# An encoder layer on one core: the first tile of the output projection prepared inside attention, two experts' weights loaded together, and the routing of the last tiles rearranged

**Profile.** How to read it: one execution, slowest core, us unless ns; L and a number is a source line. 1 busy time by engine, 2 the same in 40 slices (tenths; PEclk the granted TensorE clock), 3 DMA queues, 4 the chain that set the end, 5 groups by cost and what they waited for, 6 DMA issues and landing times. The chain is left out here.

```text
span 1246.3 us, 17463 instructions
## 1 busy us (share of the span) xinstructions
PE 1091.4 (88%) x6089; PEld 810.1 (65%) x6089; DVE 653.2 (52%) x1260; ACT 480.6 (39%) x997; POOL 282.6 (23%) x367
## 2 busy tenths in 40 slices
PE   5799999999679999888887999926999999999945
PEld 4688888888446666666666777714766666666622
DVE  2522222222135555566653787773777766676538
ACT  2412222222124444466662322113666555565412
POOL 0100000000014542233332343341222123214113
PEclk8899999999879999999998989956999999999978
DMA  8712222222547232051202211137999999999565
GB/s 255 235 41 87 87 80 73 84 87 78 148 117 256 64 81 64 2 164 63 64 1 73 85 51 68 43 111 249 324 360 374 354 334 348 345 327 317 203 246 192
DMA packets 162943, 203.60 MB, mean 163 GB/s; under 512 B 31473, under 2 KB 132465, under 8 KB 162865
## 3 DMA queue, kind: packets, MB, share of 16 engines
q1 hardware_dynamic: 153072, 184.70, 45.6%
q0 software_dynamic: 9792, 17.88, 3.9%
HBM read 172.25 MB, written 46.02 MB: 175 GB/s over the span
## 5 line engine op out<-in xcount | busy, mean ns | idle before, releaser
L1751 DVE TENSOR_TENSOR wlo<-wgu,whi 128x1024 fp32r<-128x1024 f32 x128 | 150.6, 1220 | 2.7 <-ACT whi L1114 2.3
L1556 DVE TENSOR_REDUCE nmax<-ps 128x1 f32<-128x1024 f32 (+5 forms) x144 | 98.1, 722 | 101.6 <-PE ps L896 93.3
L759 PE MATMUL ps<-w_in_sb,xT 128*128 128x512 f32 (+2 forms) x360 | 133.4, 371 | 8.9 <-DVE w_in_rest L1485 8.9
L759 PE MATMUL ps<-w_in_sb,xTl 128*128 128x512 f32 (+2 forms) x360 | 128.1, 356 | 0.0
L1114 ACT ACTIVATE whi<-wgu 128x1024 fp32r<-128x1024 f32 x128 | 127.9, 1056 | 0.0
L759 PE MATMUL ps<-w_in_rest,xT 128*128 128x512 f32 (+2 forms) x360 | 127.1, 353 | 0.0
L880 PE MATMUL ps<-hk,hq 64*128 64x512 f32 (+4 forms) x416 | 88.6, 528 | 40.0 <-ACT pr L1242 27.1
L1078 PE MATMUL ps<-wdn,hidT 128*128 128x512 f32 x256 | 115.5, 594 | 5.8 <-DVE hidT L1764 5.8
L1242 ACT ACTIVATE pr<-ps,nmax 128x1024 f32<-128x1024 f32 (+5 forms) x144 | 101.7, 712 | 31.0 <-DVE nmax L1556 29.9
L1058 PE MATMUL ps<-whi,hgT 128*128 128x512 f32 x256 | 104.7, 409 | 5.8 <-DVE hgTl L1742 5.8
L1897 POOL TENSOR_TENSOR rsum<-psums,const 128x2 f32<-128x2 f32 (+1 forms) x72 | 56.6, 785 | 230.6 <-ACT pr L1242 230.6
(11 more groups left out here) (198 smaller groups left out, 2107.9 us busy)
## 6 DMA issues: line engine op xcount, KB each, us to landing
wgu<-in_w_exp_gate SPq DMA_DIRECT2D x32, 1024.0 KB, 10.2
wgu<-in_w_exp_up SPq DMA_DIRECT2D x32, 1024.0 KB, 14.1
wdn<-in_w_exp_down SPq DMA_DIRECT2D x32, 1024.0 KB, 13.8
yy<-pair_d SPq DMA_DIRECT2D x8, 1024.0 KB, 12.2
w_in_raw<-in_w_in SPq DMA_DIRECT2D x3, 2048.0 KB, 10.4
x_in<-in_x_prompt SPq DMA_DIRECT2D x8, 512.0 KB, 3.5
w_raw<-in_w_out SPq DMA_DIRECT2D x1, 4096.0 KB, 13.6
xr<-in_x_prompt SPq DMA_DIRECT2D x8, 512.0 KB, 3.5
```

What stands on the lines that cost most here:

```text
L759: mm = pe.matmul(ps[:, bank, 0:n], x[p][:, k, :].bitcast(F32R), w[:, k, c0:c0 + n].bitcast(F32R), start=k == 0 and i == 0, stop=k == KD - ...
L1556: v.tensor_reduce(nmax[a.p][0:R, m:m + 1], sc, AX.X, ALU.max, negate=True).then_inc(S["max_done"], 1)
L1751: v.tensor_tensor(wlo[w][:, k, :].bitcast(F32R), wgu[w][:, k, :], whi[s % 2][:, k, :], ALU.subtract).then_inc(S["wlo_made"], 1)
```

**Starting point.**

| what | value |
|---|---|
| time, median of 3 runs | 1243.88 us (1242.73 to 1248.12) |
| profiled execution: own time, span | 1248.14 us, 1246.3 us |
| TensorE matmul busy | 1091.4 us, 88% of the span |
| VectorE busy | 653.2 us, 52% |
| ScalarE busy | 480.6 us, 39% |
| GpSimd busy | 282.6 us, 23% |
| DMA | 203.60 MB, mean 163 GB/s |

**Computes.**

```python
def block_output(x, mla_o, diff_o, w_out, ln1_g, ln1_b, ln2_g, ln2_b, w_rg, b_rg, w_re, b_re, w_g, w_u, w_d):
    merged = jnp.concatenate([mla_o.reshape(B, S, -1), diff_o.reshape(B, S, -1)], -1)   # diff_o: RMS-normed per head
    a = jnp.einsum('bsm,md->bsd', merged, w_out)
    h = layer_norm(ALPHA * x + a, ln1_g, ln1_b)
    return layer_norm(ALPHA * h + hier_moe(h, w_rg, b_rg, w_re, b_re, w_g, w_u, w_d), ln2_g, ln2_b)

def hier_moe(h, ...):     # top group of 4, then top 2 of its 8 experts; 32 experts in all
    g_logit = t @ w_rg + b_rg; g_idx = argmax(g_logit); g_w = softmax(g_logit)[g_idx]
    e_in = (t @ w_re + b_re)[g_idx]; top_p, top_i = top_k(softmax(e_in), 2); top_p /= sum(top_p)
    hid = silu(t @ w_g[e]) * (t @ w_u[e])
    y = sum over the two experts of g_w * top_p * (hid @ w_d[e])
```

**Modification.** The per-head squares, scaling, transposes, copy and remainder of tile 0, and the squares and scaling of tile 1, are placed into steps of the last attention unit; buffers are re-placed so that they lie over tiles that this unit no longer uses. Expert 3's weights are loaded together with expert 2's, right after the last projection. The logits go to PSUM bank 4 (bank 6 for tile 8) instead of 6, the positions of the last two tiles to bank 5; the projection signals each half; tile 8's projection has tile 7's transposes between its halves, its last addition moves from GpSimd to VectorE, and tile 8's choice comes ahead of tile 7's listing. The zeroing of the gather buffers is left out.

```diff
+END = STEPS - len(ORDER)
+PRE = {END + 2: "squares0", END + 3: "stage0", END + 4: "turn0", END + 5: "squares1", END + 6: "stage1"}
...
         m3 = [region]
+        sqj = place(m3, "sqj", [P, HD, VD])
+        mst = place(m3, "mst", [P, HD * VD])
+        mT, mTl = [], []
+        for p in range(2):
+            mT.append(place(m3, f"mT{p}", [P, KD, P]))
+            mTl.append(place(m3, f"mTl{p}", [P, KD, P]))
         xr = [place(m3, f"xr{p}", [P, D]) for p in range(2)]
...
+        def lg_bank(t):
+            return 6 if isinstance(t, int) and t == NT else 4
+        def pos_bank(t):
+            return 5 if isinstance(t, int) and t >= NT - 2 else 7
...   # SyncE
-            for t in range(6, NT + 1):
+            for t in range(6, NT):
                 body3(t, t % 2)
-            sp.wait_ge(S["op_made"], NT + 1)
+            sp.wait_ge(S["half_made"], 2 * (NT + 1))
             load_expert(2)
+            load_expert(3)
+            body3(NT, NT % 2)
...
                 load_lists(q, 0)
-            load_expert(3)
...   # TensorE, in attention's step2(k)
+                if PRE.get(k) == "turn0":
+                    pe.wait_ge(S["pT_lo"], TURNED[k, 0, 0][1])
+                    mT_of(0, 4)
                 if a.exists:
                     values(a)
...   # TensorE, output projection and routing
+            def project(t, p, half):
+                if half == 0:
+                    pe.wait_ge(S["mTl_made"], t + 1)
+                    need(pe, S["res_done"], 2 * (t - 1))
...
+                mm.then_inc(S["half_made"], 1)
...
                 pe.wait_ge(S["h_done"], t + 1)
-                need(pe, S["shift_done"], t)
+                need(pe, S["rows_done"], t - 1)
...
             def body3(t, p):
+                if isinstance(t, int) and t == NT:
+                    project(t, p, 0)
+                    hT_of(t - 1, 1 - p)
+                    project(t, p, 1)
+                    positions(t - 2, p)
+                    route(t - 1, 1 - p)
+                    return
...
-            pe.wait_ge(S["om_done"], STEPS_M)
-            pe.wait_ge(S["od_done"], STEPS - STEPS_M)
+            for name, n in zip(("pT_lo", "pT_hi"), turned(STEPS - 1)):
+                need(pe, S[name], n)
+            mT_of(1)
+            pe.wait_ge(S["exp_done"], 2 * STEPS)
             pe.wait_ge(S["wo_lo"], KD)
-            for t in range(-3, 2):
+            for t in range(2):
...   # ScalarE, in attention's step2(k)
+                if PRE.get(k) == "squares0":
+                    act.wait_ge(S["o_made"], STEPS - len(ORDER))
+                    act.wait_ge(S["od_done"], k - STEPS_M)
+                    head_squares(0, 0)
+                if PRE.get(k) == "turn0":
+                    mT_copy(0, 0, 4)
+                if PRE.get(k) == "squares1":
+                    act.wait_ge(S["od_done"], k - 1 - STEPS_M)
+                    head_squares(1, 1)
...   # VectorE, in attention's step2(k)
+                if PRE.get(k) == "stage0":
+                    stage(0, 0)
+                if PRE.get(k) == "turn0":
+                    rest_of_mT(0, 0, 4)
+                if PRE.get(k) == "stage1":
+                    stage(1, 1)
...   # VectorE, layer norm and routing
                 for half in range(2):
                     c = slice(512 * half, 512 * (half + 1))
+                    ve_.wait_ge(S["half_made"], 2 * t + half + 1)
+                    v.scalar_tensor_tensor(out=r1[p][0:R, c], in0=xr[p][0:R, c], scalar=ALPHA, in1=ps[0:R, 2 * p + half, :],
+                                           op0=ALU.mult, op1=ALU.add).then_inc(S["res_done"], 1)
+                    ve_.wait_ge(S["res_done"], 2 * t + half + 1)
                     ch.inc(v.bn_stats(bst[p][0:R, half, :], r1[p][0:R, 512 * half:512 * (half + 1)]))
...
+                if isinstance(t, int) and t == NT:
+                    ve_.wait_ge(S["ln_mul"], t + 1)
+                    v.tensor_tensor(xr[p][0:R, :], r1[p][0:R, :], b1b[0:R, :], ALU.add).then_inc(S["h_done"], 1)
...
             def body3(t, p):
+                if isinstance(t, int) and t > NT:
+                    if t == NT + 1:
+                        choose(t - 1, 1 - p)
+                    list_rows(t - 2, p)
+                    return
...   # GpSimd
             for n in range(STEPS):
                 sums(Step(n))
+                if PRE.get(n - 3) in ("squares0", "squares1"):
+                    head_rms(*((0, 0) if PRE[n - 3] == "squares0" else (1, 1)))
...
-                if t == NT:
-                    po.wait_ge(S["op_made"], NT + 1)
-                    for k in range(AHEAD):
-                        ins = g.memset(hg[k][:], 0.0)
-                    ins.then_inc(S["hg_zero"], 1)
...
-            po.wait_ge(S["hg_zero"], 1)
+            po.wait_ge(S["half_made"], 2 * (NT + 1))
```

More of the change, by code:

```diff
@@ L287, in build @@
         m2 = [region]
-        hq = [place(m2, f"hq{p}", [P, TOK]) for p in range(2)]
-        hk = [place(m2, f"hk{p}", [P, KEYS]) for p in range(2)]
-        hv = [place(m2, f"hv{p}", [P, 11, VD]) for p in range(2)]
+        hq, hk, hv = [], [], []
+        for p in range(2):
+            hq.append(place(m2, f"hq{p}", [P, TOK]))
+            hk.append(place(m2, f"hk{p}", [P, KEYS]))
+            hv.append(place(m2, f"hv{p}", [P, 11, VD]))
         pr = [[place(m2, f"pr{p}{m}", [P, SEQ]) for m in range(2)] for p in range(2)]
@@ L306, in build @@
         m3 = [region]
+        sqj = place(m3, "sqj", [P, HD, VD])
+        mst = place(m3, "mst", [P, HD * VD])
+        mT, mTl = [], []
+        for p in range(2):
+            mT.append(place(m3, f"mT{p}", [P, KD, P]))
+            mTl.append(place(m3, f"mTl{p}", [P, KD, P]))
         xr = [place(m3, f"xr{p}", [P, D]) for p in range(2)]
-        mT = [place(m3, f"mT{p}", [P, KD, P]) for p in range(2)]
-        mTl = [place(m3, f"mTl{p}", [P, KD, P]) for p in range(2)]
         r1 = [place(m3, f"r1{p}", [P, D]) for p in range(2)]
         hT = place(m3, "hT", [P, KD, P])
-        mst = place(m3, "mst", [P, HD * VD])
-        sqj = place(m3, "sqj", [P, HD, VD])
         g1b, b1b = place(m3, "g1b", [P, D]), place(m3, "b1b", [P, D])
@@ L395, in build @@
             s_made max_done exp_done mix_done t_lo t_hi pT_lo pT_hi o_made om_done od_done r_done rt_copied kpe_in
-            wo_in wo_hi wo_lo mTl_made ph3_in sub_in hsq_done hrs_done md_done mT_made mT_copied op_made res_done ln_stat ln_rstd
+            wo_in wo_hi wo_lo mTl_made ph3_in sub_in hsq_done hrs_done md_done mT_made mT_copied half_made res_done ln_stat ln_rstd
             ln_mul h_done hT_made hT_copied lg_made shift_done exp3_done picks_done hm_done ent_free
             pre_made rows_done cnt_made swp_done
-            hg_zero hgT_made hgT_copied hgTl_made whi_made wlo_made gu_made silu_done hid_done hidT_made hidT_copied dn_made
+            hgT_made hgT_copied hgTl_made whi_made wlo_made gu_made silu_done hid_done hidT_made hidT_copied dn_made
             y_lo y_hi fstat frstd fmul fmean fin_done f_out sum_made sum_read ln2_in""".split()
@@ L904, in turn_p @@
                     pe.wait_ge(S["exp_done"], 2 * a.n + m + 1)
+                if a.n == END + 6 and half == 0:
+                    pe.wait_ge(S["mTl_made"], 1)
                 if BANK_BEFORE[a.n, m, half] is not None:
@@ L956, in step2, with mT_of @@
                     scores(d)
+            def mT_of(t, bank=5):
+                pe.wait_ge(S["md_done"], t + 1)
+                need(pe, S["mTl_made"], t)
+                for k in range(HD):
+                    mm = turn(bank, k * P, mst[:, k * P:(k + 1) * P], P, P)
+                mm.then_inc(S["mT_made"], 1)
             pe.wait_ge(S["qT_copied"], NT + 1)
@@ L963, in _ @@
                 step2(k)
[L967 to L984, removed]
+            def project(t, p, half):
+                if half == 0:
+                    pe.wait_ge(S["mTl_made"], t + 1)
+                    need(pe, S["res_done"], 2 * (t - 1))
+                for k in range(KD):
+                    cols = slice(512 * half, 512 * (half + 1))
+                    for n, (m, w) in enumerate(((mT, w_o), (mT, w_ol), (mTl, w_o))):
+                        mm = pe.matmul(ps[:, 2 * p + half, :], m[p][:, k, :].bitcast(F32R), w[:, k, cols].bitcast(F32R),
+                                       start=k == 0 and n == 0, stop=k == KD - 1 and n == 2)
+                mm.then_inc(S["half_made"], 1)
             def hT_of(t, p):
                 R = rows_of(t)
+                if isinstance(t, int) and t == 0:
+                    pe.wait_ge(S["od_done"], STEPS - STEPS_M)
                 pe.wait_ge(S["h_done"], t + 1)
-                need(pe, S["shift_done"], t)
+                need(pe, S["rows_done"], t - 1)
                 for k in range(KD):
@@ L999, in route @@
                 pe.wait_ge(S["hT_copied"], t + 1)
+                need(pe, S["shift_done"], t) if lg_bank(t) == 4 else pe.wait_ge(S["hT_copied"], NT + 1)
                 if isinstance(t, int) and t == 0:
@@ L1002, in route @@
```

(74 more changed lines are left out.)

**Estimate beforehand.** Around the change, the kernel was taken as bound by two handovers with TensorE nearly idle, and between them by TensorE itself. Savings of 8.6 + 6 = 14.6 us off 1243.9 gave about 1229.5 us, range 1220 to 1239.

**Effect.** Faster: a run takes 1.1% less time than it did.

The changed kernel takes 1230.81 us (median of four runs, 1229.9 to 1234.03) against 1244.62 us: a ratio of 0.989 (95% interval 0.9861 to 0.992), 13.8 us less. The time lies in the range given, 1.3 us above the forecast. The profiled execution took 1229.9 us, its span is 1228.1 us; that of before, with a span of 1246.3 us, was the slowest of its four runs, so the two spans differ by 18.2 us, more than the medians do.

What follows compares the result with a forecast made beforehand.

Steps and rivals of the forecast that it cites:

- Its own terms: The two forecast savings: net 8.6 us at the end of attention and 6 us at the end of routing.
- The first handover: End of attention to end of first output projection: 22.7 us becomes 12.1, less 2 us charged, net 8.6 us.
- The charge: Attention's last unit: 2 us charged for steps stretched by the added ScalarE and VectorE work.
- The full clock behind it: First output projection: 48 matmuls at the full-clock spacing of 0.233 us, 11.2 us, instead of starting at half clock.
- The last scatter: End of routing: VectorE's chain about 5 us shorter, but GpSimd scatters tile after tile, so 3 us counted.
- The wait of the last tile's transposes: End of routing: 9.99 us wait for the choice of the tile before, to be taken away by own banks.
- The gather: First expert's rows: no longer beside 3 MB of weights, they should land about 3 us sooner.
- the tail's sum: End of routing: 3 us at the last scatter and about 3 us at the gather, together 6 us.
- The pass-through: Expert stage: TensorE is busy throughout, so an earlier start should pass to the end.
- The way to a slower time: Early expert loads delay list scatters and h's store, attention stalls 6.5 us: about 1250 us; slower by over 0.5% 0.03.

**Why the prediction was right in its sum, and which terms were off.**

The measured gain is 13.8 us (1244.62 to 1230.81) and, in a second comparison, 15.0 us (1247.13 to 1232.16). Its main cause is the removal of idle time of TensorE at two handovers. In two pairs of profiles the handover from attention to the output projection fell by 9.36 us each time (11.65 to 2.29 and 11.66 to 2.30), for 1.6 us that attention's last unit grew; the tail from the last projection's end to the first expert's rows fell by 6.72 and 5.84 us. That makes 14.5 and 13.6 us. Beside these, the projection stage between the two was 2.5 us shorter in one pair and 2.2 us longer in the other, and the last unit began 1.8 and 2.9 us sooner; these two differ between profiles of one program as well.

That both handovers count is shown by runs: with the preparation of the first tiles alone taken out of the changed kernel it took 1238.56 us, with expert 3's weights alone loaded behind the lists again 1234.68, and with TensorE alone held for 11.73 us ahead of the first projection 1244.42, 12.3 us above the same kernel without the wait. Without the preparation the rest of the change still took 6.1 us off (1244.65 to 1238.56). The new banks, the new order of the last two tiles, the moved addition and the zeroing left out were not tried one by one.

That the forecast of about 1229.5 us came within 1.3 us is in part luck. Its own terms, 8.6 and 6 us off 1243.9, give 1229.3. The same two steps come to 9.6 and 6.7 us in the first pair of profiles, 16.3 in all and 2.5 more than the median gain: the terms missed by about 1 us each, and the projection stage did not keep its lead in every run.

**The first handover: right in kind, 1.0 us too small.** The prediction counted 22.7 us from attention's last matmuls to the end of the first projection, set 12.1 us in its place, and charged 2 us for stretched steps: 8.6 us net. The traces show 11.5 us in place of the 12.1 (653.76 to 665.23), as the transposes ahead of the projection cost 0.2 us and not 0.9, and the last unit grew by 1.60 us (34.51 to 36.11). From that unit's start the first projection ends 9.6 us earlier. The charge was nearly right: of ScalarE's 3.2 and VectorE's 1.8 us more busy time (20.88 to 24.06, 21.23 to 23.02) most fell into idle time. TensorE's own busy time in the unit grew by 0.5 us (28.61 to 29.10), its idle time by 1.1.

**The full clock behind it: counted as kept, and not shown to be.** About 2 us of that step were half-clock matmuls (0.63 us each up to 667 us) that now take 0.39 to 0.48. They do run at full clock, but the projection stage, 143.12 and 143.20 us long before, took 140.62 and 145.39 in two profiles of the same changed kernel, at granted clocks of 0.94 and 0.91: half-clock stretches come later in it, at varying places. Without this part the handover is worth 7.8 us (9.36 less 1.60).

**The last scatter: mis-sized, 4.1 us instead of 3, and only half of the shorter chain for the reason given.** The prediction had VectorE's chain from the last projection's end to the last list shortened by about 5 us by choosing the last tile's experts before listing the tile ahead. It became 6.05 us shorter (27.84 to 21.79). The trace of before shows three pieces that are gone after:

```profile
812.99 2.33 DVE L1682 SCALAR_TENSOR_TENSOR gates<-exped,gates 128x1 f32<-128x1 f32 x1
...
825.32 3.65 POOL L1938 MEMSET hg<- 128x1024 f32 x4 [4.84 <-DMA list_d<-entry,row]
826.02 0.19 DVE L1694 SCALAR_TENSOR_TENSOR where<-ps,const 128x32 f32<-128x32 f32 x1 [3.30 <-PE ps L1011]
...
826.76 0.42 DVE L1698 CAST row<-rowf 128x2 uint32<-128x2 f32 x1
...
828.16 0.83 DVE L1654 TENSOR_SCALAR ohg<-wgt,top 64x4 f32<-64x4 f32 x1
```

VectorE's 3.30 us of waiting for the list positions of tile 7, which stood behind tile 8's transposes on TensorE, is gone with the new order and the banks. Another 2.2 us is a small operation that lasted as long as GpSimd's addition beside it (2.33 us, 0.16 after the addition moved to VectorE), and 0.9 us two small ones beside GpSimd's zeroing (0.42 and 0.83 us, 0.17 and 0.22 without it); the prediction had put these at nothing. The moved addition itself, 1.22 us on VectorE, was made up by the projection's signal at each half, by which the layer norm ahead of it was done 1.2 us sooner. As forecast, not all of it came through: GpSimd waited 2.11 us for the scatter before to land, a wait that was hidden before, so that the last scatter began 2.86 us after its list and not 0.88. So 4.07 us arrived (28.72 to 24.65).

The wait of the last tile's transposes, which own banks were to take away, fell from 9.99 us, for the choice of tile 7, to 6.62 us, for the listing of tile 6: that step came true in part. What is left of it cost nothing here: the logits behind these transposes were done at 807.25, and VectorE came to them at 807.61.

**The gather: mis-sized, 4.0 us instead of 3.** It takes 4.21 us where it took 8.25 beside 3 MB of weights; with that load alone put back it took 8.19 us again, and the kernel 2.5 to 3.9 us more.

**A term that was missing: 1.4 us lost between the last scatter and the lists' load.** The last tile's two scatter issues took 1.78 and 1.95 us instead of 0.93 and 1.38, and from the first of them to the loading of the lists 5.15 us passed instead of 3.71. The early loads are not the reason: with expert 3's put back behind the lists the issues took 1.79 and 1.95 us. Both issues now begin while VectorE subtracts two tiles, as only the second did before; the last section shows what goes with that. So the tail's sum was 6.7 us (5.8 in the second pair) for the 6 forecast.

**The pass-through: right.** The expert stage and the end took 396.92 us after 396.35, and 394.9 to 397.0 in all eight profiles, so an earlier start arrives whole. The way to a slower time did not come about: attention's last unit grew by 1.6 us and not 6.5, and the early loads did not delay the scatters. The second of them held up the last store of h by 4.9 us, still 20 us ahead of its reader.

What stays open: the preparation alone, added to the kernel before, gained only 4.0 us in its median (1244.65 to 1240.63; ratio 0.9962, 0.9937 to 0.9987), though its trace keeps a lead of 8.1 us to the last projection's end; taken out of the changed kernel it cost 6.4 to 7.75 us (1238.56 less 1232.16 or 1230.81). The two parts measured singly, 4.0 and 6.1 us, leave 3.7 of the 13.8 unexplained. The runs of the kernel before spread from 1238 to 1251 us, those above 1247.5 at a mean granted clock of 0.933 to 0.938 and those below 1240.5 at 0.942 to 0.945, so part of the difference may be the clock that each run is granted; no profile of before near 1238 us shows which stage it is.

**What to carry to other kernels.**

Look for the stretches where the busiest engine waits for a chain of small steps on others, and put the chain into the stage ahead, where those engines are idle: 5.0 us more busy time on ScalarE and VectorE cost 1.6 us there and removed 9.4. Large transfers that nobody needs yet belong into a stretch without an urgent one; 3 MB issued beside a gather doubled its time. When a chain gets shorter, add up its pieces before crediting one reason: here 3.3 of 6.05 us went with the new order. Where the granted clock moves a stage by several microseconds from run to run, compare the length of the stages that wait, which repeat, and let a kernel with one added wait tell what an idle microsecond is worth.

**What was not expected of the hardware.**

The granted clock of an unchanged program differed enough between two executions to move one 140 us stage by 4.8 us (0.94 and 0.91), with the waits around it equal to 0.01 us.

GpSimd's scatter issue took 0.97 us at 816.14, and 1.78 and 1.95 us at 819.22 and 821.31, where both began inside a stretch in which VectorE subtracts two tiles in SBUF (timeline of the changed kernel):

```profile
817.85 4.62 DVE L1812 TENSOR_TENSOR wlo<-wgu,whi 128x1024 fp32r<-128x1024 f32 x4
```

Before, the first of these two issues began 0.61 us ahead of that stretch (0.93 us) and the second inside it (1.38 us). The expert stage of the same trace repeats this. From the last projection on, 27 of GpSimd's 70 indirect DMA issues begin while VectorE makes this subtraction: 26 of them took 1.17 to 1.97 us and one 1.02. The other 43 took 0.96 to 1.07 us, even where the subtraction began 0.03 us later:

```profile
1029.73 1.01 POOL L2011 DMA_INDIRECT pair_d<-y,tab  x1 [5.28 <-DVE y L1832]
1029.76 2.36 DVE L1812 TENSOR_TENSOR wlo<-wgu,whi 128x1024 fp32r<-128x1024 f32 x2 [0.58 <-ACT whi L1148]
1031.05 1.97 POOL L2004 DMA_INDIRECT hg<-h_d,tab  x1 [0.31 <-issue]
```

So a slower issue goes with a start inside the subtraction; no run moved one of the two alone.

The same pair of engines met in the last layer norm before the change, where a 128x1 operation of VectorE, shown above, lasted as long as GpSimd's addition beside it (timeline of the kernel before):

```profile
812.97 2.33 POOL L1868 TENSOR_TENSOR xr<-r,b1b 64x1024 f32<-64x1024 f32 x1 [2.17 <-DVE r L1647]
```

With the addition on VectorE itself that small operation took 0.16 us. The Trainium skill, SBUF — State Buffer, section "Who interferes with whom", states that a VectorE instruction with two inputs in SBUF contends with a GpSimd instruction that reads SBUF. By that rule, the trace agrees on the addition (2.33 us for both). Whether the slower issues have the same cause no run shows.
